# Split fp32r products for the feed-forward, the output and the second input projection, with weights in 512 KB pieces

### What does this kernel compute?

```python
def token_mix(x, ...):
    z = x @ p['w_in'] + p['b_in']
    u_a, u_b, z_ga, z_gb = jnp.split(z, [512, 1024, 2048], axis=-1)
    out_a, pool_new = pool_mixer(u_a, ...)
    out_b, h_re, h_im = ssm_mixer(u_b, ...)
    merged = (jax.nn.sigmoid(z_ga) * (out_a @ p['w_proj_a'])
              + jax.nn.sigmoid(z_gb) * (out_b @ p['w_proj_b']))
    return merged @ p['w_out'], pool_new, h_re, h_im

def swiglu(x, wg, wu, wd):
    return (jax.nn.silu(x @ wg) * (x @ wu)) @ wd

for l in range(2):
    y = layer_norm(ALPHA * y + token_mix(y, ...), ln1_g[l], ln1_b[l])
    f = swiglu(y, w_ffn_gate, w_ffn_up, w_ffn_down) if l == 0 else moe_swiglu(y, ...)
    y = layer_norm(ALPHA * y + f, ln2_g[l], ln2_b[l])
```

### What does the change do?

The products of the dense feed-forward, of the output projections of both layers and of layer 1's input projection become three fp32r products each, as in the experts. The input projection of layer 0 and the pooling, GLU and branch projections stay plain f32. The ring becomes four raw pieces of 512 KB and four pairs of high and low parts in the same memory. ScalarE and VectorE split pieces at fixed places in their own order of work: ahead of each tile they empty, up to a limit. Rows are split too: the normalized rows (x_hi, x_lo), the merged rows (m_hi, m_lo) and the hidden rows (h_hi, h_lo). Four output tiles share the pieces, and all but the last two pieces of a group are used for all four tiles in turn. The second layer's S5 input matrices and kernel rows move from the dense feed-forward to the second mixer, behind its pooling; its S5 outputs move to the down stage. Layer loads move from ScalarE's queue to SyncE's.

```diff
+RAWS = 4
+PIECE = 1024
+FGROUPS = [range(a, min(a + 4, NFT)) for a in range(0, NFT, 4)]
...
+    def add_rows(key, src, split=True):
+        for h in range(src.shape[0] // (2 * P)):
+            add((*key, h), src[2 * P * h:2 * P * h + 2 * P, :], split)
...
+        for c in range(2):
+            add_rows(("pb", l, c), w["w_proj_b"][l][:, 512 * c:512 * c + 512], False)
+        for c in range(2):
+            add_rows(("out", l, c), w["w_out"][l][:, 512 * c:512 * c + 512])
         if l == 0:
-            for c in range(NFT // 2):
+            for c, fs in enumerate(FGROUPS):
                 for name in ("w_ffn_gate", "w_ffn_up"):
-                    add((name, c), w[name][0][:, 256 * c:256 * c + 256], 8, 256)
-            for m in range(4):
-                for a in range(0, NFT, 8):
-                    b = min(a + 8, NFT)
-                    add(("down", m, a), w["w_ffn_down"][0][P * a:P * b, 256 * m:256 * m + 256], b - a, 256)
+                    src = w[name][0][:, P * fs[0]:P * fs[-1] + P]
+                    if len(fs) == 4:
+                        add_rows((name, c), src)
+                    else:
+                        for h in range(2):
+                            add((name, c, h), src[512 * h:512 * h + 512, :])
+            for c in range(2):
+                add_rows(("down", c), w["w_ffn_down"][0][:, 512 * c:512 * c + 512])
...
+def split_limits(tiles, plan, groups):
+
+
+    at = {key: i for i, (key, _, _, _, _) in enumerate(plan)}
+    group_of = {t: pieces for names, pieces in groups.values() for t in names}
+    last_of = {names[-1]: pieces for names, pieces in groups.values()}
+    limits, done = {}, 0
+    for key in tiles.keys:
+        pieces = group_of.get(key, ())
+        sure = max([done] + [at[p] + 1 for p in pieces[:-2]])
+        limits[key] = sum(split for _, _, _, _, split in plan[:sure + RAWS])
+        done = max([sure] + [at[p] + 1 for p in last_of.get(key, ())])
+    return limits
 
...
+            for i, (key, src, k, n, split) in enumerate(plan):
+                if i == RAWS:
                     load_columns(sp, COLUMNS[2:], cols_in)
-                if i >= RING:
-                    sp.wait_ge(used, i - RING + 1)
-                sp.dma_start(ring[i % RING][:, 0:k * n].rearrange("p (k n) -> p k n", k=k), src)\
-                    .then_inc(landed[i % RING], 16)
+                    load_layer(sp, 0)
+                if key == ("w_ffn_gate", 0, 0):
+
+                    sp.wait_ge(rows_out, 16 * 2)
+                    sp.wait_ge(states_out, 16 * 4)
+                    load_layer(sp, 1)
+                if i >= RAWS:
+                    sp.wait_ge(w_lo_ready if plan[i - RAWS][4] else whole_used, place[i - RAWS] + 1)
+                sp.dma_start(piece[i % RAWS][:, 0:k * n].rearrange("p (k n) -> p k n", k=k), src)\
+                    .then_inc(piece_landed[i % RAWS], 16)
...
+            def weights_hi(limit):
+
+                nonlocal n_hi
+                for j in range(n_hi, limit):
+                    i = split_plan[j]
+                    act.wait_ge(piece_landed[i % RAWS], 16 * (i // RAWS + 1))
+                    if j >= RAWS:
+                        act.wait_ge(used, j - RAWS + 1)
+                    n = plan[i][2] * plan[i][3]
+                    act.activation(piece_hi[j % RAWS][:, 0:n], piece[i % RAWS][:, 0:n], ACT.Copy).then_inc(w_hi_ready, 1)
+                n_hi = max(n_hi, limit)
+
+            def trunk_tile(key):
+                weights_hi(split_limit[key])
+                return tile_in(act, key)
...
+            def weights_lo(limit):
+
+                nonlocal n_lo
+                for j in range(n_lo, limit):
+                    i = split_plan[j]
+                    n = plan[i][2] * plan[i][3]
+                    dve.wait_ge(w_hi_ready, j + 1)
+                    tt(piece_lo[j % RAWS][:, 0:n], piece[i % RAWS][:, 0:n], piece_hi[j % RAWS][:, 0:n], ALU.subtract)\
+                        .then_inc(w_lo_ready, 1)
+                n_lo = max(n_lo, limit)
+
+            def next_lo(before):
+
+                weights_lo(min(n_lo + 1, split_limit[before]))
...
+                def low(k):
+                    dve.wait_ge(x_next, KD * n + k + 1)
+                    dve.scalar_tensor_tensor(out=x_lo[:, k, :], in0=rT[:, k, :], scalar=colT[:, bias + k:bias + k + 1],
+                                             in1=x_hi[:, k, :], op0=ALU.add, op1=ALU.subtract).then_inc(x_lo_ready, 1)
...
+                    if k > 0 and l < DEPTH - 1:
+                        low(k - 1)
+                if l < DEPTH - 1:
+                    low(KD - 1)
...
+            def merged_lo(l, m):
+                dve.wait_ge(m_hi_ready, KD * l + m + 1)
+                tt(m_lo[:, m, :], gates[:, 8 + m, :], m_hi[:, m, :], ALU.subtract).then_inc(m_ready, 1)
...
                 if l == 0:
                     s5_outputs(0)
-                    s5_inputs(0)
-                    kernel_rows(0)
+                s5_inputs(l, ("gate", l, 8))
+                kernel_rows(l)
...
-                for f in range(NFT):
-                    wait_emptied(dve, ("fg", f))
-                    tt(hT[:, f, :], silu_f[:, f % 2, :], tile_in(dve, ("fu", f))[:, 0:T], ALU.mult)\
-                        .then_inc(emptied["d"], 1)
-
-                    if f == 3:
+                for c, fs in enumerate(FGROUPS):
+                    for f in fs:
+                        ps = trunk_tile(("fu", f))
+                        wait_emptied(dve, ("fg", f))
+                        tt(silu_f[:, f % 4, :], silu_f[:, f % 4, :], ps[:, 0:T], ALU.mult).then_inc(emptied["d"], 1)
+                    for f in fs:
+                        dve.wait_ge(h_hi_ready, f + 1)
+                        tt(h_lo(f), silu_f[:, f % 4, :], h_hi[:, f, :], ALU.subtract).then_inc(h_lo_ready, 1)
+                    if c == 0:
                         c_rows(1)
-                    if f == 5:
-                        s5_tables(1)
-                    if f == 9:
-                        s5_outputs(1)
-                    if f == 14:
-                        s5_inputs(1)
-                kernel_rows(1)
+                    if c == 1:
+                        s5_tables(1, (("fg", 8), ("fu", 8)))
+                s5_outputs(1, ("down", 0))
...
+            def halves(key):
+
+                i = piece_at[key]
+                _, _, k, n, _ = plan[i]
+                j = place[i]
+                pe.wait_ge(w_lo_ready, j + 1)
+                return [v[j % RAWS][:, 0:k * n].rearrange("p (k n) -> p k n", k=k) for v in (piece_hi, piece_lo)]
...
+            def in_order(names, pieces):
+
+                early = [(m, p) for p in pieces[:-2] for m in range(len(names))]
+                return early + [(m, p) for m in range(len(names)) for p in pieces[-2:]]
+
+            def project(group, rhs, ready=None):
+
+                names, pieces = groups[group]
+                ps, wt, first = {}, {}, {}
+                for p in pieces:
+                    first[p] = sum(plan[piece_at[q]][2] for q in pieces[:pieces.index(p)])
+                for m, p in in_order(names, pieces):
+                    if m not in ps:
+                        ps[m] = claim(names[m])[:, 0:T]
+                    if p not in wt:
+                        wt[p] = halves(p) if len(rhs) == 2 else whole(p)
+                    n_k = wt[p][0].shape[1]
+                    for kk in range(n_k):
+                        k = first[p] + kk
+                        if ready and m == 0:
+                            ready(k)
+                        at = slice(P * m, P * m + P)
+                        end = p == pieces[-1] and kk == n_k - 1
+                        sig = filled if end else None
+                        last = m == len(names) - 1 and kk == n_k - 1
+                        if len(rhs) == 2:
+                            mm(ps[m], wt[p][0][:, kk, at], rhs[0](k), k == 0, False)
+                            mm(ps[m], wt[p][1][:, kk, at], rhs[0](k), False, False)
+                            mm(ps[m], wt[p][0][:, kk, at], rhs[1](k), False, end, through(sig) if last else sig)
+                        else:
+                            mm(ps[m], wt[p][0][:, kk, at], rhs[0](k), k == 0, end, through(sig, whole_used) if last else sig)
+
+            def rows_of(*parts):
+                return [lambda k, t=t: t[:, k, :] for t in parts]
...
+                for c in range(len(FGROUPS)):
+                    project(("fg", c), rows_of(x_hi, x_lo),
+                            (lambda k: (pe.wait_ge(x_next, k + 1), pe.wait_ge(x_lo_ready, k + 1))) if c == 0 else None)
+                    project(("fu", c), rows_of(x_hi, x_lo))
+                    if c == 0:
+                        c_transposed(1)
+                for c in range(2):
+                    project(("down", c), [lambda f: h_hi[:, f, :], h_lo], lambda f: pe.wait_ge(h_lo_ready, f + 1))
```

(78 more changed lines are left out.)

426 lines of the change are left out of this document (214 added, 212 removed).

### Where does the old version spend its time?

How to read it: one execution, slowest core, us unless ns; L and a number is a source line. 1 busy time by engine, 2 the same in 40 slices (tenths; PEclk the granted TensorE clock), 3 DMA queues, 4 the chain that set the end, 5 groups by cost and what they waited for, 6 DMA issues and landing times.

```text
span 1764.6 us, 23037 instructions
## 1 busy us (share of the span) xinstructions
PE 1707.0 (97%) x8571; PEld 1396.7 (79%) x8571; DVE 1181.1 (67%) x1272; ACT 852.4 (48%) x740; POOL 52.8 (3%) x89
## 2 busy tenths in 40 slices
PE   7998999999999899999999999999999999999994
PEld 3886888888868778788888888888888888888883
DVE  6924324521121323788898888998998988988986
ACT  1221020000021121677777777777777677777771
POOL 2010000002000000200000000000000000000001
PEclk9998999999999999899999999999999999999997
DMA  8243444446423324499899899899999998998990
GB/s 256 103 136 84 128 128 144 148 152 157 151 78 111 121 76 143 146 360 373 311 365 386 309 365 383 301 374 356 332 369 335 347 380 322 353 379 310 366 348 25
DMA packets 228468, 441.67 MB, mean 250 GB/s; under 512 B 21712, under 2 KB 65664, under 8 KB 228398
## 3 DMA queue, kind: packets, MB, share of 16 engines
q1 hardware_dynamic: 210688, 432.06, 69.1%
q0 software_dynamic: 2432, 5.34, 1.5%
q10 hardware_dynamic: 15294, 3.52, 1.1%
HBM read 437.06 MB, written 1.93 MB: 249 GB/s over the span
## 4 chain that ended last, share of the span: by engine, by line
PE 89%; DVE 6%; issue 3%; ACT 1%; DMA 0%; DVEq 0%; ACTq 0%; POOL 0%
PE bank L1393 85%; PE bank L1403 3%; DVE w_lo L836 2%; DVE ssm L836 2%; DVE r_all L836 1%; ACT y_hi L773 1%; DVE ssm L1205 0%; DMA wide<-in_x_sample_dram 0%; DVE y_lo L1295 0%; DVE wide L1065 0%; DVE ssm L1356 0%; DVE scr L836 0%; DVE wide L836 0%; DVE ssm L1366 0%; DVEq L1205 0%
## 5 line engine op out<-in xcount | busy, mean ns | idle before, releaser
L836 DVE TENSOR_TENSOR w_lo<-weights,w_hi 128x2048 fp32r<-128x2048 f32 x336 | 765.2, 2289 | 99.6 <-ACT w_hi L782 95.4
L782 ACT ACTIVATE w_hi<-weights 128x2048 fp32r<-128x2048 f32 x336 | 644.4, 1920 | 190.6 <-PE bank L1393 190.5
L1393 PE MATMUL bank<-w_hi,xg_hi 128*128 128x512 f32 x896 | 357.9, 399 | 2.5 <-DVE xg_lo L836 1.1
L1393 PE MATMUL bank<-w_hi,xg_lo 128*128 128x512 f32 x896 | 351.0, 392 | 0.0
L1393 PE MATMUL bank<-w_lo,xg_hi 128*128 128x512 f32 x896 | 350.1, 391 | 0.0
L1393 PE MATMUL bank<-xT,weights 128*128 128x264 f32 x1344 | 303.4, 389 | 0.0
L1393 PEld LDWEIGHTS bank<-xT,weights 128*128 128x128 f32 x1344 | 257.1, 192 | 45.9 <-issue 1.7
L1393 PEld LDWEIGHTS bank<-w_hi,xg_hi 128*128 128x128 f32 x896 | 168.9, 189 | 42.0 <-DVE w_lo L836 4.7
L1393 PEld LDWEIGHTS bank<-w_hi,xg_lo 128*128 128x128 f32 x896 | 168.7, 188 | 37.0
L1393 PEld LDWEIGHTS bank<-w_lo,xg_hi 128*128 128x128 f32 x896 | 169.2, 189 | 33.0
L1393 PE MATMUL bank<-w_hi,hidT_hi 128*128 128x512 f32 x448 | 175.0, 391 | 0.0
(11 more groups left out here) (267 smaller groups left out, 1354.7 us busy)
## 6 DMA issues: line engine op xcount, KB each, us to landing
weights<-in_w_moe_gate_dram SPq DMA_DIRECT2D x112, 1024.0 KB, 6.8
weights<-in_w_moe_up_dram SPq DMA_DIRECT2D x112, 1024.0 KB, 6.8
weights<-in_w_moe_down_dram SPq DMA_DIRECT2D x112, 1024.0 KB, 6.4
weights<-in_w_in_dram SPq DMA_DIRECT2D x24, 1024.0 KB, 5.2
weights<-in_w_ffn_gate_dram SPq DMA_DIRECT2D x11, 1024.0 KB, 5.3
weights<-in_w_ffn_up_dram SPq DMA_DIRECT2D x11, 1024.0 KB, 5.3
weights<-in_w_out_dram SPq DMA_DIRECT2D x8, 1024.0 KB, 5.1
weights<-in_w_ffn_down_dram SPq DMA_DIRECT2D x8, 1024.0 KB, 5.1
```

The lines of the kernel that those rows point to most:

```text
L782: act.activation(w_hi[s % PAIRS][:, :], ring_slot[:, :], ACT.Copy).then_inc(w_hi_ready, 1)
L836: return dve.tensor_tensor(out, a, b, op)
L1393: ins = pe.matmul(out, lhsT, rhs, start=start, stop=stop, skip_group_check=True)
```

### How fast was the old version?

| | before |
|---|---|
| median of three executions | 1771.05 us |
| profiled execution, its time | 1766.4 us |
| its span | 1764.6 us |
| mean granted TensorE clock | 0.979 |
| TensorE busy | 1707.0 us (97%) |
| VectorE busy | 1181.1 us (67%) |
| ScalarE busy | 852.4 us (48%) |
| chain that ended last: share of TensorE | 89% |

### Did it help?

New time over old: 0.9736, so faster.

The changed kernel takes 1722.68 us (median of 4 executions, 1721.83 to 1726.12) where the kernel before takes 1771.17 us: the ratio is 0.9736, with a 95% interval of 0.9712 to 0.9759, or 48.5 us less. 77 us less was forecast.

What follows compares the result with a forecast made beforehand. The prediction took TensorE to bound every touched stage: 1771 us, less 92 for cheaper products, plus 15 for stalls, gives 1694 us, range 1674 to 1724.

Steps and rivals of the forecast that it cites:

- 92 off and 15 on: Whole kernel: 87 us off by 816 products and about 5 by the second input's 512-column products; 15 us of stalls on.
- TensorE bounds every stage that is touched, and all of the gain lies on the path: Stages the change touches: TensorE busy throughout at a granted clock of 0.97 to 1.00, so all the gain shortens the path.
- A product as three fp32r ones takes 336 ns, 107 less: Converted products of 264 columns: three fp32r products of about 112 ns each replace one plain f32 product of 443 ns.
- the 87 forecast: Gate and up, down, output projections and second input: 816 products at 107 ns less each, 87 us.
- the load hides: Row gather: fp32r products of 128 columns start 0.11 us apart with new weights each, so a load hides behind its neighbour.
- 12 to 18 us come back as stalls, since VectorE works in order: Converted stages and input splits behind the layer norms: VectorE's order, with four pieces ahead, costs 12 to 18 us.
- The way to a slower kernel: Converted products: loads not hiding behind 264 columns, 495 against 443 ns, giving about 1815 us; slower had chance 0.06.
- the stated range: Whole kernel's time: 1674 to 1724 us, around a forecast of 1694 us.

### Why was the prediction too good, and what made the time?

**The main cause of the gain is the price of a product.** A product of 128 rows and 264 columns costs 445 ns in plain f32 and, as three fp32r products of split operands, 365 ns. With the weights of every converted product taken from one pair of split pieces, so that none waits for a split, the kernel took 1690.2 us; with one f32 product in place of the three on the same weight stream it took 1755.2 us. The difference, 65.0 us, is the gross gain. In the two traces the converted stages are 70.6 us shorter (816 products of 264 columns at 80 ns are 65 us, and the stage of the 24 products of 512 columns in the second input went from 21.4 to 16.9); the first layer's mixer, which neither run changes, took 3.4 us longer in the run with the splits left out, with more of it at the lower clock.

The account, in medians of runs: 1769.9 us before; 14.7 us off without any change of the products (1755.2); 65.0 us off by the products (1690.2); 32.5 us on by the splits and the waits for them (1722.7), at the output projections perhaps also by a stream of four raw pieces in place of eight. The forecast had 92 off and 15 on.

Point by point:

- **TensorE bounds every stage that is touched, and all of the gain lies on the path.** Right for the products: with 105 of the 106 splits left out, gate and up, down and the output projections fell to the bare time of their products, TensorE busy throughout. In the changed kernel itself VectorE's order holds TensorE up in the same stages: 6.6 of 140.2 us of gate and up and 5.6 of 72.7 us of down are idle.
- **A product as three fp32r ones takes 336 ns, 107 less.** This step failed by its size, and it is the largest single miss in the terms that the forecast had: the three take 365 ns, 80 less, which makes 65 us of the 87 forecast. The forecast took the row gather's 0.11 us between products of 128 columns as proof that the load hides, and then gave 264 columns half of an f32 record's 222 ns, 111 ns. The load does hide at 264 columns, but the gather's 0.11 us does not show it: that is a floor. With the third of the three products narrowed, it cost 0.111 us at 128 columns, 0.112 at 192 and 0.117 at 256, if the two full ones kept their 0.1215; and the experts' products start 0.227 us apart at 512. From 264 to 512 that is 0.425 ns a column, close to 2.4 GHz, and each product takes 11 to 14 ns beyond its columns, where an f32 record of 222 to 223 ns has 2 to 3 for two sweeps, so that half of one leaves nearly all of this out. The experts' rows were in the trace before: 512 columns take 213 ns at 2.4 GHz, 227 were there to be read, and the same 14 ns on 110 would have given 124. The Trainium skill, page "TensorE: Matmul & The Clock Gate", section "Back-to-back issue gap", puts the gap of isolated matmuls at full clock at N / 2.4 + 2.5 ns, and says that in a stream of loads and matmuls both set the spacing. Its formula gives an estimate of 112.5 ns at 264 columns, where these fp32r products take 121; for two sweeps of 264 the estimate is 222.5, and the f32 records do stand 222 to 223 ns apart. For fp32r the measurement decides.
- **12 to 18 us come back as stalls, since VectorE works in order.** Right in kind, half in size, and the second step that failed: 32.5 us, shown by leaving out 105 of the 106 splits (that run also lets the weight stream reach eight raw pieces ahead). Leaving out only the second layer's S5 tables and S5 outputs, which VectorE makes between pieces, gave back 18.0 us, and the feed-forward then ran within about 1 us of its time without splits, with four raw pieces as in the changed kernel; so there it was VectorE's order and not the reach of the stream. In the down stage one split of 1.22 us stood behind each S5 operation of 2.55 us: a piece every 3.73 us, where TensorE uses one in 2.9. What remains, about 14 us by medians, lies for the most part in three places of the traces: the two output projections, which took 27.6 and 28.9 us where they take 23.7 each without splits; the layer norms behind the first of them and behind the feed-forward, 15.0 and 12.1 us from the last product to the next stage in place of 10.4; and the second layer's input stage, some 4 us. At the output projections the chain of waits runs through the landing of the first raw pieces, their two splits and the splitting of the merged rows; which of these costs most was not tried apart, nor whether more raw pieces alone would help there. In the first layer norm VectorE splits a gate piece, landed at 219.3 us, before it goes on with the layer norm's rows. The forecast named the engine, the S5 tables, the second layer's S5 inputs and the splits behind the layer norms, but not the output projections. It did not check the rate of pieces inside a table, and it left out the clock: in or shortly after gaps of 1.6, 3.1 and 4.0 us begin stretches granted at 0.50, 1.2 GHz, in which a product takes 0.22 us. With the splits gone these stretches are not there. The Trainium skill, page "TensorE: Matmul & The Clock Gate", section "What's actually happening", says that the throttled clock is the default and activity releases it. These rows agree: 0.50 at the gaps, 1.00 in the same stages with the gaps gone.
- **A step left out.** The forecast had no term for the S5 stages, and one change there gave about 13 us. VectorE's chain of operations that makes the S5 states takes 13 us and needs two of three tiles of partial sums (the chunk tiles) at its start; the kernel before waits for all three, and the pooling branch's projection then waits 4.2 us in the first mixer and 3.5 in the second for the bank that the chain holds, with products at the lower clock behind. The changed kernel asks for the third tile only at the end of the chain. With the early start undone and VectorE reading that tile itself, the kernel took 1736.4 us, 13.7 more. With VectorE reading it but the early start kept it took 1722.1: the start of the chain is the cause, not the engine that drains the bank. The copy on ScalarE without the early start was not tried. Of the 14.7 us that came without any change of the products, 10.2 are seen in these projections in the two traces; what makes up the rest was not tried.
- **The way to a slower kernel was a load that does not hide.** It does hide at 264 columns: three products take 365 ns, three times the 110 ns of their columns and 35 ns more; the 165 ns a product of that way is far off.

The forecast of 77 us less was too high by 28.5: 27 too much for the products (92 against 65), 17.5 too little for the stalls (15 against 32.5), and 14.7 of gain not foreseen; the three make 29.8, and the rest is the spread between sets of runs. That the time still fell inside the stated range, at its slow end, is owed to that gain: without it the kernel would stand near 1737 us.

### What carries over to other kernels?

Price a product by rows of its own kind at the nearest larger width, with the constant read from them; rows at a small width may show a floor. Where an engine must prepare operands between its other work, compare the rate inside its longest task, one piece per task step, with the rate at which TensorE uses pieces, and add the half clock that can follow a gap. And read a diff for what an engine waits for before a chain: a tile asked for later was worth 13 us here, and nothing in the change's description tells of it.

### What was not expected of the hardware?

- A narrow product does not show its cost at its own place. With 128 columns the next product started 0.06 us later, and the one after that 0.17 us later in place of 0.12; only the sum of three, 0.354 against 0.365 us, showed that 136 columns fewer had saved 0.011 us.
- At the full clock fp32r products carry 11 to 14 ns beyond their columns at both widths (121 at 264, 227 at 512), where f32 records carry 2 to 3 (222 to 223 for twice 264 columns). At the lower clock nothing is left of it: 220 ns at 264 columns in the changed kernel, 427 at 512 in the kernel before. The floor doubles there: the row gather's products of 128 columns, 0.11 us apart at the full clock, are 0.213 us apart from 721.7 us on in the kernel before, where the granted clock is 0.50.
- Short gaps cost more than themselves: between 190 and 460 us the changed kernel had some 24 us at the 0.50 clock, and the kernel with the splits left out had none between 176 and 531 us. Not every gap does it: that kernel keeps a gap of 1.6 us in each layer norm there, at 1.00 before and after.
